# Cached scores and values of the sample streams in 32-column strips of the array, four batches in turn

**Trace summary.** The page is one execution under the profiler, slowest core; times in us unless marked ns, Lnnn a source line. Parts: engine busy times, 40 slices in busy tenths (PEclk is TensorE's granted clock), DMA queues, the critical chain, the costliest instruction groups (busy, mean ns, idle before and its releaser), DMA issues.

```text
span 1838.3 us, 28271 instructions
## 1 busy us (share of the span) xinstructions
PE 1802.0 (98%) x10445; PEld 1696.6 (92%) x10445; DVE 562.2 (31%) x912; ACT 518.2 (28%) x1265; POOL 364.3 (20%) x324
## 2 busy tenths in 40 slices
PE   8999999999999999999999999999999999899998
PEld 7999999998999999888988898888989888799998
DVE  5333333323000000133342434324243433454311
ACT  6221212221111111243342434324243433422111
POOL 3121212211121221330211203021121200331211
PEclk9999999999999999999999999989999999889999
DMA  4111111111222212422232323213232122434344
GB/s 154 46 46 34 34 46 46 45 35 36 72 83 68 79 63 83 129 74 68 64 97 75 96 61 101 61 58 96 74 100 61 49 61 68 136 126 146 86 111 126
DMA packets 227898, 142.23 MB, mean 77 GB/s; under 512 B 8150, under 2 KB 220710, under 8 KB 227804
## 3 DMA queue, kind: packets, MB, share of 16 engines
q1 hardware_dynamic: 227804, 140.94, 25.9%
HBM read 112.98 MB, written 27.93 MB: 77 GB/s over the span
## 4 chain that ended last, share of the span: by engine, by line
PE 96%; DMA 1%; issue 1%; ACT 1%; SPq 1%; DVE 0%; POOL 0%; DVEq 0%; ACTq 0%; POOLq 0%
PE bank_p L70 21%; PE bank_p L71 20%; PE bank_p L72 20%; PE bank_o L1088 6%; PE bank_z L1040 4%; PE bank_t L1101 3%; PE bank_s L1060 3%; PE bank_o L71 3%; PE bank_o L70 3%; PE bank_o L72 3%; PE bank_t L1077 2%; PE bank_t L1053 2%; PE bank_z L71 1%; PE bank_z L70 1%; PE bank_z L72 1%
## 5 line engine op out<-in xcount | busy, mean ns | idle before, releaser
L70 PE MATMUL bank_p<-x_hi,w_hi 128*128 128x384 f32 (+1 forms) x1024 | 349.9, 342 | 5.0 <-ACTq L551 4.3
L71 PE MATMUL bank_p<-x_lo,w_hi 128*128 128x384 f32 (+1 forms) x1024 | 347.6, 339 | 0.0
L72 PE MATMUL bank_p<-x_hi,w_lo 128*128 128x384 f32 (+1 forms) x1024 | 347.4, 339 | 0.0
L153 POOL TENSOR_TENSOR w_lo<-w_raw,w_hi 128x1024 fp32r<-128x1024 f32 x56 | 139.5, 2490 | 557.0 <-ACT w_hi L148 557.0
L70 PE MATMUL bank_p<-wqkv_hi,x_hi 128*128 128x384 f32 (+1 forms) x640 | 226.3, 354 | 4.0 <-DVE v_rows L1326 4.0
L71 PE MATMUL bank_p<-wqkv_lo,x_hi 128*128 128x384 f32 (+1 forms) x640 | 217.7, 340 | 0.0
L72 PE MATMUL bank_p<-wqkv_hi,x_lo 128*128 128x384 f32 (+1 forms) x640 | 217.7, 340 | 0.0
L70 PEld LDWEIGHTS bank_p<-x_hi,w_hi 128*128 128x128 f32 x1024 | 193.2, 189 | 7.2 <-POOL w_lo L153 4.6
L72 PEld LDWEIGHTS bank_p<-x_hi,w_lo 128*128 128x128 f32 x1024 | 193.1, 189 | 0.0
L71 PEld LDWEIGHTS bank_p<-x_lo,w_hi 128*128 128x128 f32 x1024 | 193.1, 189 | 0.0
L1343 DVE TENSOR_TENSOR_SCAN one_minus_beta<-one_minus_beta 128x1040 f32<-128x1040 f32 (+8 forms) x72 | 108.0, 1500 | 66.9 <-ACT one_minus_beta L1192 66.3
(11 more groups left out here) (204 smaller groups left out, 3146.3 us busy)
## 6 DMA issues: line engine op xcount, KB each, us to landing
w_raw<-in_w_in SPq DMA_DIRECT2D x48, 512.0 KB, 3.8
cache_k_rows<-in_cache_k SPq DMA_DIRECT2D x64, 256.0 KB, 3.0
cache_v_rows<-in_cache_v SPq DMA_DIRECT2D x64, 256.0 KB, 3.0
wqkv_raw<-in_w_in SPq DMA_DIRECT2D x24, 512.0 KB, 5.3
m_part_scratch<-gates_out SPq DMA_DIRECT2D x8, 576.0 KB, 2.8
gate_scratch<-gates_out SPq DMA_DIRECT2D x8, 576.0 KB, 2.8
gate_s<-gate_scratch SPq DMA_DIRECT2D x8, 576.0 KB, 3.9
m_part<-m_part_scratch SPq DMA_DIRECT2D x8, 576.0 KB, 4.9
```

The lines of the kernel that those rows point to most:

```text
L70: pe.matmul(out, lh(k), rh(k), start=k == 0, stop=False)
L71: pe.matmul(out, lh(k), rl(k), start=False, stop=False)
L72: mm = pe.matmul(out, ll(k), rh(k), start=False, stop=k == KC - 1)
L153: pool.tensor_tensor(self.lo[:, s, :, :], self.raw[:, s, :, :], self.hi[:, s, :, :].bitcast(F32), ALU.subtract).then_inc(self.lo_ok, 1)
```

**Old kernel.**

- median of three runs: 1832.25 us (1830.78 to 1842.19)
- the profiled execution, first to last instruction: 1838.3 us
- TensorE matmul busy: 1802.0 us, 98%
- TensorE weight load busy: 1696.6 us, 92%
- VectorE, ScalarE, GpSimd busy: 31%, 28%, 20%
- mean granted TensorE clock: 0.972 of full speed
- instructions: 28271
- HBM traffic: 113 MB read, 28 MB written, mean 77 GB/s

**Task.**

```python
DEC_BATCH, DEC_SEQ, PAST_LEN, SB_HEADS, SB_HEAD_DIM = 8, 16, 512, 8, 128

def stick_breaking(q, k, v, q_pos, k_pos):
    z = jnp.einsum('bqhd,bkhd->bhqk', q, k).astype(jnp.float32) * scale
    mask = (k_pos[None, :] < q_pos[:, None])[None, None]
    log_beta = jax.nn.log_sigmoid(z)
    log_1m_beta = jnp.where(mask, jax.nn.log_sigmoid(-z), 0.0)
    suffix = lax.cumsum(log_1m_beta, axis=3, reverse=True) - log_1m_beta
    a = jnp.where(mask, jnp.exp(log_beta + suffix), 0.0)
    return jnp.einsum('bhqk,bkhd->bqhd', a.astype(v.dtype), v)

# sample_layer
    k_all = jnp.concatenate([k_past.astype(k.dtype), k], axis=1)   # (8, 528, 8, 128)
    v_all = jnp.concatenate([v_past.astype(v.dtype), v], axis=1)
    o = stick_breaking(q, k_all, v_all, q_pos, k_pos).reshape(bsz, s, SB_DIM)
    y_s = jax.nn.silu(z_s) * o
```

**Modification.** The eight streams are taken as four pairs. The array's 128 output columns are taken as four strips of 32, strip c for pair c (streams 2c and 2c+1). A load of keys or values now brings 128 cache rows of four streams (one of each pair: all even ones, then all odd ones) instead of 512 rows of one stream; the number of loads, their size and the 512-byte pieces are the same.

- Scores: `cache_scores(j)` makes four float32 matmuls, one into each 32-partition strip of `bank_s`, with 32 weight columns (16 queries of one stream, 16 zero columns) and the 128 keys of that stream moving. There are still eight calls per head, at the same places. The eight turnings of keys per head stay as they are.
- Values: the operands are exchanged. The 32 columns of the sample weights of pair c are the weights, the 128 value columns are moving, and the output (rows by value columns) lies in strip c of `bank_s`, columns 0 to 127 for the even streams and 128 to 255 for the odd ones. Four matmuls over the new rows come before the first and before the fifth call. The calls stand at the end of slots 5 to 8, behind the prompt weighing, and no longer use a turning bank.
- In slot 9, ScalarE copies the 256 columns out of `bank_s` in one instruction (`copy_values`), TensorE turns them with two transposes (`turn_values`), and ScalarE copies of each the rows that count into `o_turned`. VectorE's gate multiplication waits for the second of these copies.
- GpSimd fills the query weights with two copies of 64 columns instead of one of 128. The list of turning-bank uses has 38 entries per head instead of 44.

```diff
-FIRST_T, NT, NGROUPS = TILES, 44, 14
+FIRST_T, NT, NGROUPS = TILES, 38, 14
+QUADS, KEYS = 4, PAST // P
...
         if slot <= 3:
             after += [("k", 2 * slot)] + groups[2:] + [("k", 2 * slot + 1)]
-        if slot > SAMPLE_UNIT and slot < UNITS:
-            after += [("v", 2 * (slot - SAMPLE_UNIT - 1)), ("v", 2 * (slot - SAMPLE_UNIT - 1) + 1)]
+        if slot == UNITS:
+            after += [("o", 0), ("o", 1)]
...
-    cache_k = d["cache_k"][0].rearrange("b (n p) h d -> b p n h d", p=P)
-    cache_v = d["cache_v"][0].rearrange("b (n p) h d -> b p n h d", p=P)
+    cache_k = d["cache_k"][0].rearrange("(c s) (n p) h d -> s n p c h d", s=2, p=P)
+    cache_v = d["cache_v"][0].rearrange("(c s) (n p) h d -> s n p c h d", s=2, p=P)
...
-        def load_v(h, b):
-            sp.dma_start(vc[:, b % 2, :, :], cache_v[b][:, :, bass.ds(h, 1), :].rearrange("p n o d -> p n (o d)")
-                         ).then_inc(v_in[b % 2], 16)
...
+        def load_v(h, j):
+            src = cache_v[j // KEYS, j % KEYS]
+            sp.dma_start(vc[:, j % 2, :, :], src[:, :, bass.ds(h, 1), :].rearrange("p c o d -> p c (o d)")
+                         ).then_inc(v_in[j % 2], 16)
...
+            def next_values(j):
+                if j + 2 < NB or nxt:
+                    hold(sp, cache_values_ok, NB * h + j + 1)
+                    load_v(h if j + 2 < NB else h + 1, (j + 2) % NB)
...
-            pool.tensor_copy(qbd[:, :].rearrange("p (b w) -> p b w", w=P + DS)[:, :, 0:DS],
-                             qk[:, par, 0, SAMPLE0:TOK].rearrange("p (b j) -> p b j", j=DS)).then_inc(qbd_ok, 1)
+            q = qk[:, par, 0, SAMPLE0:TOK].rearrange("p (c s j) -> p c s j", s=2, j=DS)
+            for s in range(2):
+                pool.tensor_copy(qbd[:, :, s, s * DS:(s + 1) * DS], q[:, :, s, :]).then_inc(qbd_ok, 1)
...
-        def turn_cache(h, plan, b):
-            num, bank = turn_bank(h, plan, ("k", b))
-            pe.wait_ge(k_in[b % 2], 16 * (NB // 2 * h + b // 2 + 1))
+        def turn_cache(h, plan, j):
+            num, bank = turn_bank(h, plan, ("k", j))
+            pe.wait_ge(k_in[j % 2], 16 * (NB // 2 * h + j // 2 + 1))
             pe.wait_ge(t_out, num + 1)
-            for n in range(PAST // P):
-                mm = pe.transpose(bank[:, n * P:(n + 1) * P], kc[:, b % 2, n, :], c.ident[:, :])
+            for q in range(QUADS):
+                mm = pe.transpose(bank[:, q * P:(q + 1) * P], kc[:, j % 2, q, :], c.ident[:, :])
             mm.then_inc(t_full, 1)
 
-        def cache_scores(h, plan, b):
-            if b == 0:
-                pe.wait_ge(qbd_ok, h + 1)
-            pe.wait_ge(t_out, turn_bank(h, plan, ("k", b))[0] + 1 + 2)
-            pe.matmul(c.bank_s[:, 0:PAST], qbd[:, b * P:(b + 1) * P], kt[:, b % 2, :],
-                      start=b == 0, stop=b == NB - 1).then_inc(kq_ok, 1)
+        def cache_scores(h, plan, j):
+            s, n = j // KEYS, j % KEYS
+            if j == 0:
+                pe.wait_ge(qbd_ok, 2 * h + 2)
+            pe.wait_ge(t_out, turn_bank(h, plan, ("k", j))[0] + 1 + 2)
+            for q in range(QUADS):
+                mm = pe.matmul(c.bank_s[32 * q:32 * (q + 1), n * P:(n + 1) * P], qbd[:, q, s, :],
+                               kt[:, j % 2, q * P:(q + 1) * P], start=j == 0, stop=s == 1, skip_group_check=True)
+            mm.then_inc(kq_ok, 1)
...
-        def cache_values(h, par, plan, b):
-            num, bank = turn_bank(h, plan, ("v", b))
+        def cache_values(h, par, plan, j):
+            s, n = j // KEYS, j % KEYS
+            if j == 0:
+                pe.wait_ge(t_out, turn_bank(h, plan, ("a", SAMPLE_UNIT, 1))[0] + 1 + 2)
+            outs = [c.bank_s[32 * q:32 * (q + 1), s * P:(s + 1) * P] for q in range(QUADS)]
+            if n == 0:
+                for q in range(QUADS):
+                    pe.matmul(outs[q], ats[:, PAST + 32 * q:PAST + 32 * (q + 1)], v[:, par, SAMPLE_TILE, :],
+                              start=True, stop=False)
+            pe.wait_ge(v_in[j % 2], 16 * (NB // 2 * h + j // 2 + 1))
+            for q in range(QUADS):
+                mm = pe.matmul(outs[q], ats[:, n * P + 32 * q:n * P + 32 * (q + 1)], vc[:, j % 2, q, :],
+                               start=False, stop=n == KEYS - 1)
+            mm.then_inc(cache_values_ok, 1)
+        def turn_values(h, plan, s):
+            num, bank = turn_bank(h, plan, ("o", s))
+            pe.wait_ge(cache_values_out, h + 1)
             pe.wait_ge(t_out, num + 1)
-            pe.wait_ge(t_out, turn_bank(h, plan, ("a", SAMPLE_UNIT, 1))[0] + 1 + 2)
-            pe.wait_ge(v_in[b % 2], 16 * (NB // 2 * h + b // 2 + 1))
-            pe.matmul(bank[:, 0:DS], v[:, par, SAMPLE_TILE, :], ats[:, PAST + b * DS:PAST + (b + 1) * DS],
-                      start=True, stop=False)
-            for n in range(PAST // P):
-                mm = pe.matmul(bank[:, 0:DS], vc[:, b % 2, n, :], ats[:, n * P + b * DS:n * P + (b + 1) * DS],
-                               start=False, stop=n == PAST // P - 1)
-            mm.then_inc(t_full, 1)
+            pe.transpose(bank[:, 0:P], os[:, s, :], c.ident[:, :]).then_inc(t_full, 1)
...
+                if slot > SAMPLE_UNIT and slot < UNITS:
+                    cache_values(h, par, plan, 2 * (slot - SAMPLE_UNIT - 1))
+                    cache_values(h, par, plan, 2 * (slot - SAMPLE_UNIT - 1) + 1)
...
-        def copy_o(h, plan, b):
-            num, bank = turn_bank(h, plan, ("v", b))
+        def copy_values(h):
+            hold(act, cache_values_ok, NB * h + NB)
+            act.activation(os[:, :, :], c.bank_s[:, 0:2 * P].rearrange("p (s d) -> p s d", s=2),
+                           ACT.Copy).then_inc(cache_values_out, 1)
+        def copy_o(h, plan, s):
+            num, bank = turn_bank(h, plan, ("o", s))
             act.wait_ge(t_full, num + 1)
-            act.activation(ot[:, SEQ + b * DS:SEQ + (b + 1) * DS], bank[:, 0:DS], ACT.Copy).then_inc(t_out, 1)
+            act.activation(ot[:, SEQ:LIVE].rearrange("p (c s j) -> p c s j", s=2, j=DS)[:, :, s, :],
+                           bank[:, 0:P].rearrange("p (c s j) -> p c s j", s=2, j=DS)[:, :, s, :],
+                           ACT.Copy).then_inc(t_out, 1)
...
+                if slot == UNITS:
+                    copy_values(h)
...
-            dve.wait_ge(t_out, turn_bank(h, plan, ("v", NB - 1))[0] + 1 + 2)
+            dve.wait_ge(t_out, turn_bank(h, plan, ("o", 1))[0] + 1 + 2)
...
-            b.qbd = c.sb(rest, "q_block_diagonal", [P, NB * (P + DS)])
+            b.qbd = c.sb(rest, "q_by_quadrant", [P, QUADS, 2, 2 * DS])
+            b.os = c.sb(rest, "o_samples", [P, 2, P])
```

More of the change, by code:

```diff
@@ L769, in attention @@
     beta, keep, at, ats, kc, vc, kt = buf.beta, buf.keep, buf.at, buf.ats, buf.kc, buf.vc, buf.kt
-    qbd, ot, zs = buf.qbd, buf.ot, buf.zs
+    qbd, ot, zs, os = buf.qbd, buf.ot, buf.zs, buf.os
     y_again = w3[:, :, :].rearrange("p k e -> p (k e)")
@@ L785, in attention @@
     pv_ok, o_out = c.sem("value_group_ok"), c.sem("o_out")
+    cache_values_ok, cache_values_out = c.sem("cache_values_ok"), c.sem("cache_values_out")
     k_in = [c.sem(f"cache_k_in{s}") for s in range(2)]
@@ L877, in head, with next_keys @@
             plan = plans[nxt]
-            def next_cache(kind, load, b):
-                if b + 2 < NB or nxt:
-                    hold(sp, t_full, turn_bank(h, plan, (kind, b))[0] + 1)
-                    load(h if b + 2 < NB else h + 1, (b + 2) % NB)
+            def next_keys(j):
+                if j + 2 < NB or nxt:
+                    hold(sp, t_full, turn_bank(h, plan, ("k", j))[0] + 1)
+                    load_k(h if j + 2 < NB else h + 1, (j + 2) % NB)
+            def next_values(j):
+                if j + 2 < NB or nxt:
+                    hold(sp, cache_values_ok, NB * h + j + 1)
+                    load_v(h if j + 2 < NB else h + 1, (j + 2) % NB)
             for slot in range(UNITS):
                 if slot <= 3:
-                    next_cache("k", load_k, 2 * slot)
-                    next_cache("k", load_k, 2 * slot + 1)
+                    next_keys(2 * slot)
+                    next_keys(2 * slot + 1)
                 if slot == 0 and nxt2:
@@ L908, in head @@
                     for b in range(2):
-                        next_cache("v", load_v, 2 * (slot - SAMPLE_UNIT - 1) + b)
+                        next_values(2 * (slot - SAMPLE_UNIT - 1) + b)
                 if slot and nxt:
@@ L978, in gpsimd @@
         pool.memset(half[:, :], -0.5).then_inc(half_ok, 1)
-        pool.memset(qbd[:, :], 0.0).then_inc(half_ok, 1)
+        pool.memset(qbd[:, :, :, :], 0.0).then_inc(half_ok, 1)
         pool.wait_ge(half_ok, 2)
@@ L1135, in head @@
                         turn_a(h, par, plan, u, step[2])
-                    elif step[0] == "v":
-                        cache_values(h, par, plan, step[1])
+                    elif step[0] == "o":
+                        turn_values(h, plan, step[1])
                     else:
@@ L1641, in late_buffers @@
```

(4 more changed lines are left out.)

7 lines of the change are left out of this document (4 added, 3 removed).

**After the run.** New time over old: 0.9605, so faster.

The changed kernel takes 1762.47 us, median of 4 runs (1755.15 to 1766.79), against 1832.35 us of the kernel before on the same chip (1830.78 to 1842.19, 4 runs). The ratio is 0.9605, with a 95% interval of 0.9569 to 0.9642: faster by about 70 us. I had forecast 1799 us, 33 us less. The sign was right and the time came from the places that I had named; the size was less than half of what was measured.

What follows compares the result with a forecast made beforehand. TensorE, 98% busy, was taken as the bound: 123.8 us removed against added groups, passages and smaller terms, with clock regained, summed to -33 us. Forecast 1799 us, range 1760 to 1860, the forecast's own range 1785 to 1815.

Steps and rivals of the forecast that it cites:

- u: Time of a TensorE group of four strips, 8 records; taken as 0.55 us, with neighbouring strips side by side.
- second rival: Score and value groups: all four strips side by side, u about 0.3, 1763 us; chance 0.13.
- clock: Half-clock stretches behind value slots: some 22 us lost in seven heads, 10 counted as regained (0 to 20).
- rival 4: Strip records: strips in turn with every load in the open, u 1.07, 1874 us, so slower; chance 0.22.
- calls removed: TensorE's old calls: 32 score pairs, 55.0 us, and 64 value calls, 68.8 us, together 123.8 us removed.
- 144 groups: Added strip groups on TensorE, 64 for scores and 80 for values, at 0.55 us each: 79.2 us.
- 64 passages: TensorE going into and out of strips, 8 times per head at 0.18 us: 11.5 us added (0 to 22).
- output transposes: Two added TensorE transposes per head for the outputs, 16 x 0.11 us: 1.8 us added.
- end of a head: Output turnings, copies and weighing before the next tile's squares: 0.5 us by 7 heads, 3.5 us added (0 to 8).
- copy in the last head: Copy out of the scores bank, not hidden by a projected tile in the last head: about 1 us once.
- last head: The last head waits for ScalarE and VectorE and runs at 0.59 clock: 4 us of its saving taken back.
- At nothing: DMAs, the second GpSimd query copy and ScalarE's five fewer copies per head: priced at no time.

Runs made afterwards that it cites:

- run in one strip: Changed kernel with all four matmuls of every score and value call writing into the first strip, sample outputs meaningless; 1845.7 us, ratio 1.006.
- run over all rows: Changed kernel with the weighing's 16-row items run over 128 rows, the other rows being zero; 1737.46 us, ratio 0.9462.
- calls apart: Changed kernel with the first value call of slots 5 to 8 ahead of the weighing, the second behind it; 1772.03 us, ratio 0.9648.
- squares first: Changed kernel with 128-row weighing, plus next head's tile turned and squared ahead of the two sample outputs; 1737.19 us, ratio 0.9453.
- values alone: Changed kernel with keys, queries and score calls of the kernel before, so only values run in strips; 1787.93 us, ratio 0.9746.
- scores alone: Kernel before with the change's key loads, queries and score calls, so only scores run in strips; 1812.17 us, ratio 0.9864.
- strip by strip: Changed kernel with both calls of a slot taken together, all records of one strip before the next strip's; 1776.7 us, ratio 0.9683.

**Why the prediction was half right.**

**The step that failed** is the size of u. I wrote that "records of one matmul are issued next to each other and can't overlap, but different strips share neither weights nor outputs", and made of it one record time per strip, 4 x 0.134. The first half of that sentence is true: second records do follow first ones in their own strip. The mistake is to let the other strips wait behind them. The second record of strip 0 waits, and the first records of strips 1 to 3, behind it in the program, start before it (the list of starts under the result). That was my second rival (chance 0.13, 1763 us), and it is what happened. This step alone put 144 x (0.55 - 0.218) = 48 us too much into the sum. The run in one strip shows that it is the strips and nothing else. That the rival's 1763 us meets the measured 1762 is in part luck: its u was 0.3 and the measured one 0.218, and it shared the forecast's other terms, which put both the costs and the gain of the clock too low.

**The second misreading** stands beside it. From 0.41 us for two records in a 16-row weighing I concluded that in a part of the array each load stands in front of its matmul. The starts show one load in the open (0.21) and one change of rows (0.20), and the run over all rows takes both away. I had divided two different things by two. It made 0.134 of 0.107 in the price of a record, and it carried the 0.22 that I gave to rival 4. In rival 4 there is also a slip of the sum: all other terms come to 11.8 us and not 8, so that the change breaks even at u = (123.8 - 11.8)/144 = 0.78, and not at 0.81.

The Trainium skill, TensorE: Matmul & The Clock Gate, Part 3, says that a weight load overlaps running matmuls only when its group of rows differs, and that matmuls start strictly in the order of the program. Here all strips use all rows, and the runs agree with neither: loads are hidden at 0.109 us per step even within one strip, and starts leave the program's order. The same part gives about 4 ns from tile to tile, where these starts are 6.5 ns apart, and a speedup of 2.38 for three column strips; in the middle of a pair four strips are 0.872 / 0.218 = 4.0 times faster than one, and no run here has three. My estimate from the 2.38 was 1772 us, nearer to the result than my forecast, but its u of 0.36 is not what was measured either.

Term by term, in us, for the profiled executions:

| term | predicted | measured | from |
|---|---|---|---|
| calls removed | -123.8 | -122 |, less 24 x 0.08 |
| 144 groups | +79.2 | +31.4 | 144 x 0.218 |
| 64 passages | +11.5 | +17.6 | 64 x 0.275, calls apart |
| wait for a key copy in slot 1 | 0 | +3.0 | 6 x (0.968 - 0.574) + 2 x (0.889 - 0.574) |
| output transposes | +1.8 | +2.5 | 8 x 0.31, start to start |
| end of a head | +3.5 | +2.1 | 7 x 0.3, squares first |
| copy in the last head | +1 | +0.8 | wait of L1129 |
| clock | -10 | -22 | 13 stretches x 3.4 / 2, 12 of them behind value slots |
| last head | +4 | +5 | 7.7 at equal clock, less the 2.7 seen |
| heads at loop edges, other parts | 0 | +2.2 | 0.8 at equal clock + 1.4 |
| sum | -33 | -80 | spans differ by 76.7 |

Some 3 us of this balance are open.

- **Calls removed**: a little less than I wrote. The 1.11 us of a first value call end with the step into a 16-row weighing, 0.19 us where an ordinary one is 0.11 (starts 877.746 and 877.939). That 0.08 belongs to the weighing and stays; 24 calls have it.
- **Passages**: 0.18 predicted, 0.275 measured, inside my ends of 0 and 0.35. I had not counted that the first load behind a passage is in the open on both sides.
- **Key copy**: missed. In the second slot of a head the second score call waits for ScalarE, since the first is now over in 0.2 us instead of 0.86. A faster call has no time to hide the copy of the next one:

```profile
917.03 0.42 PE L1075 MATMUL bank_s<-cache_k_turned,q_by_quadrant 128*32 128x128 f32 x8
917.64 0.43 PE L1075 MATMUL bank_s<-cache_k_turned,q_by_quadrant 128*32 128x128 f32 x8 [0.19 <-ACT cache_k_turned L1244]
918.00 0.70 PE L1052 MATMUL bank_z<-qk_turned 128*128 128x512 f32 x1
```

- **End of a head**: right in cause and near in size, wrong in the place. ScalarE copies the outputs ahead of the squares, and transposes wait for their normalising. But they are those of the last whole tile (889.89, 128 rows, 0.47 us after the record before them, where 0.11 is usual). The 16-row transpose, which I had named as the sign, starts 0.27 us after the record before it, as in the earlier trace rows:

```profile
886.77 0.23 ACT L1271 ACTIVATE o_turned<-bank_t 128x64 f32<-128x64 f32 x1 [0.72 <-PE bank_t L1129]
886.99 0.39 ACT L1214 ACTIVATE qk_turned<-bank_t 128x256 f32<-128x256 f32 x1
887.27 0.30 ACT L1202 ACTIVATE squares<-qk_rows 128x128 f32<-128x128 f32 x1
...
889.89 0.32 PE L1024 MATMUL bank_t<-ident,qk_rows 128*128 128x128 f32 x1 [0.19 <-DVE qk_rows L1373]
...
893.18 0.33 PE L72 MATMUL bank_p<-x_hi,wz_lo 128*128 128x384 f32 x1
893.45 0.23 PE L1025 MATMUL bank_t<-ident,qk_rows 16*128 16x16 f32 x1
```

- **Clock**: right in sign, half in size. I had priced the loss at 22 us and the cause as slots full of calls with 16 moving columns, and then counted on half. In the traces with strip value calls (the change, values alone, one strip) the drops behind value slots are gone (12 x 1.7 = 20 us); with scores alone they are all there. The thirteenth that is gone followed a pause at a loop edge. Such drops come and go between these traces (two before, one in the changed kernel, two in one strip), so its 1.7 us are not the change's. Why calls with 16 moving columns precede the drops is not settled by these runs.
- **At nothing**: the query copies end by 893.1 and are used at 902.1 (before: the earlier trace rows), the loads are never waited for in the heads of the changed kernel. Both right:

```profile
892.61 0.51 POOL L971 COPY q_by_quadrant<-qk_turned 128x64 f32<-128x64 f32 x2
```

- **Last head**: right. It waits for ScalarE and VectorE (the two largest waits there are 5.0 us for turned weights and 2.9 us for betas) at a clock of 0.65, and keeps most of its length.

**What to carry to other kernels.**

Narrow float32 matmuls whose outputs stand in different 32-column strips run together, even where each is two records and the program lists them pair by pair: price a group by the records of one strip, and let no strip have many records in a row (four cost nothing here, six cost 0.7 us a pair, five were not tried). Each change between strips, part of the rows and the whole array costs about 0.3 to 0.4 us for the way in and out, so calls of one kind belong together, and a small matmul over few rows, between others over the whole array, can be cheaper over all rows with zeros. Before dividing an interval by its records, look at each record's start: two steps of equal length can be two different things.

**What the runs showed of the hardware.**

- Four column strips advance together at 0.109 us per record (32 weight columns, 128 moving columns, float32), with starts 6.5 ns apart. One strip alone takes the same 0.109 per record. Starts leave the order of the program: strip by strip, strip 1 starts at 877.827, ahead of three records of strip 0 (877.930 to 878.148).
- Four records of one strip in a row hold up no other strip; with six, the next strip starts 0.25 us later, when three are left.
- Into and out of column strips: 0.275 us together. Into and out of 16 rows, ahead of whole-array records: 0.39 us.
- Twelve of 14 stretches at half clock followed slots of matmuls with 16 moving columns, without a pause of TensorE (busy 3.57 of the 3.57 us before the first; just ahead of the others it stood idle for 0.1 us at most); the other two followed pauses of 2.2 and 2.4 us. With 128 moving columns and 32 weight columns in their place, the mean of the seven heads is 1.00, whether the strips work side by side or in turn.
